# A two-block transformer kernel: four gate units become split products, and four pieces of work around them change place

## The chip, the cores and the metric

The kernel runs on one core of one Trainium2 chip. The metric is the time of one execution on the device in microseconds (us), lower is better. Engines are called PE or TensorE (matmuls; PEld is its weight load), DVE or VectorE, ACT or ScalarE, POOL or GpSimd, and SP (it issues the weight stream).

## The reference

One row batch of 256 tokens by 1024 features, float32, goes through two blocks. Only the first is touched here:

```
h = rms_norm(x, g)                       # "mix" operand
u, q, kc, vc, ks, vs, kw, vw, g_nsa, g_conv, g_attn = split(h @ w_in)
conv = silu(layer_norm(depthwise_conv31(a * sigmoid(gt)))) @ pw_w      # a, gt from u
nsa  = three gated attention branches (compressed, selected, windowed), 16 heads
y    = sigmoid(g_conv) * conv + sigmoid(g_attn) * nsa
x    = x + y @ w_out
k, v = split(mem @ wkv)                  # for the cross attention that follows
x    = x + cross_attention(rms_norm(x), k, v) @ wo
x    = x + swiglu(rms_norm(x))
```

The second block (spatial gating, dilated attention, and a product-key expert layer with 16,384 experts) follows and is not touched.

## The kernel before

**The weight stream.** All weights come as units of 128 x 1024 float32 values in the order of `STAGES`. SP loads unit u into slot u % 4 of the ring `ring_raw` as soon as VectorE has finished with the unit four before. ScalarE rounds each unit to fp32r (`hi`, L1204 to L1210, tile `ring_hi`), VectorE subtracts to get the rest (`lo`, L1789 to L1793, tile `ring_lo`), and TensorE forms a single-precision product from three fp32r matmuls (`three`, L388): high by high, high by low, low by high. The activations are split in the same way into `a_hi` and `a_lo` (tile `operand_parts`), the high half by ScalarE (`operand`, L1258), the low half by VectorE (`operand_rest`, L1826). `hi_to(n)` and `lo_to(n)` split all units before unit n that are not split yet.

**Whole units.** For the units in `WHOLE` (seven even ones of the sixteen gate units) ScalarE copies the full unit into a buffer of its own, VectorE's `lo` touches one column only, and TensorE does eight float32 matmuls straight from that buffer (`project_whole`, L403; each shows as two records on L408).

**Order.** Each engine has its order written out by hand, and semaphores tie them together. The parts that matter here, in time:

1. The first memory units (`xk`, six units, L517 to L531), the input's norm (`norm(N_MIX)`), a small product `brow` for the bucket biases, and then the mix operand. On VectorE it is made in four pairs of chunks (L1860 to L1864): `gained` writes two normed chunks, ScalarE rounds them, `operand_rest` writes the low halves. `project_two` (L450) uses the chunks as they come.
2. The units for conv, keys, queries and values. VectorE fills its time with the 240 taps of the depthwise convolution (`some_taps`, L1888; the products are L1883).
3. The attention of 16 heads in eight pairs. On TensorE (L654 to L663) pair p has the transposes of head 2p, the scores of pair p + 1, half of gate unit 2p + 1, the transposes of head 2p + 1, the other half, the values, and gate unit 2p + 2 (`gate_slot`). On VectorE (L1973 to L1991) it has `nsa_bias` for the two heads of the next pair, two taps between, a `lo_to`, three taps, `nsa_scale` and `nsa_weigh` of the next even head, three taps, the same for the odd head (of which POOL does the larger part, L1130 to L1140, except for head 15), another `lo_to`, and four taps. After the loop stand `operand_rest(O_XV)` (the low halves of the memory rows, tile `mem2`), the remaining taps and the column sum of the convolution.
4. On TensorE the last two memory units (`xkb`), which need that operand, and eight units of memory values (`xv`, `row_unit`, L468). Between them stand the two small products of the layer norm: the sum (L673) and the variance (L678). Behind the variance follow, one after the other, a square root on ScalarE, a reciprocal and eight products on VectorE (L2011), eight silus on ScalarE (L1420), and their split (L1428, L2022) as the operand of the output units `pwout`. Ring units are split in between.
5. On ScalarE the gate sigmoids (L1405, L1407) stand around the copies of the two memory units.

Of the kernel before, what the change touches and what calls it, by code (L numbers as in the profile page):

```python
# [31 lines left out]
RING = 4  # L32
# [37 lines left out]
def build(nc, stream, xT_d, memT_d, cols_d, dw_d, onehot_d, relb_d, pos_d, w1_d, w2_d, ident_d, iota_d,  # L70
          lnv_d, rope_d, wsT_d, bs_d, lc_d, skT_d, fg_d, out_d):
    ctx = ExitStack()
    with ctx:
# [237 lines left out]

        WHOLE = [U["gattn"] + n for n in range(2, 16, 2)]
        RAW = 2
# [59 lines left out]
        def _(pe):  # L373
# [145 lines left out]
            for n in range(6):  # L519
                if n < RAW:  # L520
                    project_raw(n, 4 + cj % 4, ("xk", n))
                else:
                    project_cols(U["xk"] + n, 4 + cj % 4, ("xk", n), O_MEM if n == RAW else None, last=n == 5)
                cj += 1
                if n == 4:
                    pe.wait_ge(onehot_in, 32)
                    take(2, "brow")
                    pe.matmul(bank[2][0:NH, :], relb[0:32], onehot[0:32], start=True, stop=True).then_inc(brow_done, 1)
                if n == 3:
                    pe.wait_ge(init, 2)  # L530
                    norm(N_MIX)  # L531

# [134 lines left out]
            for half in range(2):  # L667
                for t in range(TT):
                    take(2 + 2 * half + t, (f"xv{half}", t))
            row_unit(U["xv"], 0, 2)  # L670
            pe.wait_ge(csum_done, 1)
            drained(0)
            pe.matmul(bank[0][:, 0:S], ones[:], csum, start=True, stop=True).then_inc(conv_sum, 1)  # L673
            row_unit(U["xv"], 1, 2)
            take(1, "cvar")
# [3 lines left out]
            m.then_inc(conv_var, 1)  # L679
            row_unit(U["xv"], 2, 2)  # L680
            row_unit(U["xv"], 3, 2)
            for j in range(4):
# [518 lines left out]
        def _(act):  # L1201
# [56 lines left out]
            def operand(k, source, ready):  # L1258

                hi_to(FIRST_USE[k] + RING - 2)  # L1260
                for c in range(KC):
                    if c < KC - 1:
                        act.wait_ge(opnd_used, RELEASED[k] + c + 1)
                    else:
                        act.wait_ge(unit_done, FIRST_USE[k])
                    ready(c)
                    act.activation(a_hi[:, c, :], source(c), ACT.Copy).then_inc(opnd_hi, 1)
                hi_to(FIRST_USE[k] + RING - 1)
# [15 lines left out]
            for j in range(6):  # L1284
                if j == 5:
                    normed_operand(O_MIX, 0)
                if j == 1:
                    act.wait_ge(x_in, 16)
                    act.activation(sq, xT, ACT.Square).then_inc(norm_sq, 1)
                copy_cols("xk", j, kx[:, j, :])  # L1290
                if j == 4:
                    act.wait_ge(brow_done, 1)
                    act.activation(brow[0:NH, S:2 * S], bank[2][0:NH, 0:S], ACT.Copy, scale=-1.0).then_inc(bank_free[2], 1)
                if j == 3:
                    act.wait_ge(init, 2)
                    sqrt_ahead()
                    norm(N_MIX)
# [105 lines left out]
            hi_to(U["xkb"] + RING)  # L1403
            emptied(act, ("gate", 15))
            act.activation(gatt, gatt, ACT.Sigmoid).then_inc(gate_sig, 1)  # L1405
            copy_cols("xkb", 0, kx[:, 6, :])
            act.activation(gcon, gcon, ACT.Sigmoid).then_inc(gate_sig, 1)  # L1407
            copy_cols("xkb", 1, kx[:, 7, :])
            hi_to(U["xv"] + RING)
            hi_to(U["xv"] + 1 + RING)  # L1410
            for c in range(KC):
# [374 lines left out]
        def _(dve):  # L1786
# [73 lines left out]
            for c in range(0, KC, 2):  # L1860
                gained(G_MIX, hf, (c, c + 1))
                operand_rest(O_MIX, lambda c: hf[:, c, :], (c, c + 1))
                if c == 0:
                    lo_to(U["uconv"] + 2)  # L1864
            dve.wait_ge(init, 3)
# [107 lines left out]
            for pair in range(NH // 2):  # L1973
# [6 lines left out]
                if pair + 1 < NH // 2:  # L1980
                    nsa_scale(2 * pair + 2)
                    nsa_weigh(2 * pair + 2)
                some_taps(3)
                if pair + 1 < NH // 2:
# [7 lines left out]

            operand_rest(O_XV, lambda c: mem2[:, c, :])
            lo_to(U["xkb"] + RING)
# [608 lines left out]
```

## Time and profile before

| | |
|---|---|
| median of 3 runs | 1525.25 us (1524.53 to 1525.26) |
| the profiled execution's own time | 1524.18 us |
| its span | 1522.4 us |
| mean granted TensorE clock | 0.998 |
| TensorE busy | 1507.1 us, 99% of the span |
| VectorE busy | 1138.5 us, 75% |
| ScalarE busy | 919.0 us, 60% |
| mean DMA rate | 169 GB/s |

Busy times are sums over the whole span; the change touches the stretch from 20 to 280 us. A duration in a row runs from an instruction's start to its end, and neighbours on one engine overlap a little, so the distance from start to start is often shorter. An idle time in square brackets stands before the instruction and names what ended it.

### The profile page before, as it was taken

The numbers are of one execution on the slowest core, as the hardware profiler recorded it, in microseconds if no ns is written. First come the engines' busy times: TensorE is split into PE (matmuls) and PEld (weight loads), VectorE is DVE, ScalarE is ACT, GpSimd is POOL, SyncE is SP. The second block draws the span as 40 slices with busy tenths as digits, with TensorE's granted clock in tenths as the row PEclk, the third lists the DMA queues.
The fourth block names the chain that finished last, engine by engine and source line by source line (L and its number), as shares of the span: only waits on it lengthen the run. The fifth ranks groups of instructions, "written<-read, shape, count | busy, mean of one in ns | idle before, by whom it ended". The sixth has DMA issues, their size and how long they took to land.

```text
span 1522.4 us, 30070 instructions
## 1 busy us (share of the span) xinstructions
PE 1507.1 (99%) x10162; PEld 1375.7 (90%) x10162; DVE 1138.5 (75%) x2396; ACT 919.0 (60%) x1834; POOL 287.5 (19%) x358
## 2 busy tenths in 40 slices
PE   9999998999999999999999999999999999999998
PEld 8998887999999998889999999999998888888886
DVE  5899998764666566878999976888887666666665
ACT  6546787554644446755565566888886555555554
POOL 2011330000100000000000006999994000000000
PEclk9999999999999999999999999999999999999999
DMA  7573433543565554443555555444444555555553
GB/s 245 206 257 111 150 111 135 187 163 123 182 195 180 181 184 150 161 139 112 169 190 180 172 200 167 139 141 149 139 140 164 193 193 193 193 193 193 193 193 110
DMA packets 71151, 257.81 MB, mean 169 GB/s; under 512 B 8305, under 2 KB 8513, under 8 KB 70817
## 3 DMA queue, kind: packets, MB, share of 16 engines
q1 hardware_dynamic: 68112, 246.97, 48.8%
q0 software_dynamic: 2960, 9.86, 2.0%
q8 instruction: 42, 0.69, 0.2%
q14 instruction: 37, 0.30, 0.1%
HBM read 254.67 MB, written 1.08 MB: 168 GB/s over the span
## 4 chain that ended last, share of the span: by engine, by line
PE 91%; DVE 5%; ACT 2%; issue 1%; DMA 0%; POOL 0%; DVEq 0%; SPq 0%; ACTq 0%; POOLq 0%
PE bank L389 14%; PE bank L390 14%; PE bank L391 14%; PE bank L396 8%; PE bank L1052 8%; PE bank L1054 8%; PE bank L1053 8%; PE bank L398 4%; PE bank L1025 4%; PE bank L480 1%; PE bank L482 1%; PE bank L481 1%; DVE ring_lo L1792 1%; DVE arena L1883 1%; PE bank L408 1%; PE bank L496 1%
## 5 line engine op out<-in xcount | busy, mean ns | idle before, releaser
L1792 DVE TENSOR_TENSOR ring_lo<-ring_raw,ring_hi 128x1024 fp32r<-128x1024 f32 x458 | 559.6, 1226 | 201.5 <-ACT ring_hi L1210 198.6
L1210 ACT ACTIVATE ring_hi<-ring_raw 128x1024 fp32r<-128x1024 f32 (+1 forms) x460 | 480.5, 1047 | 73.8 <-PE bank L391 59.7
L389 PE MATMUL bank<-operand_parts,ring_hi 128*128 128x256 f32 x1616 | 464.0, 287 | 5.1 <-DVE operand_parts L1831 3.8
L390 PE MATMUL bank<-operand_parts,ring_hi 128*128 128x256 f32 x1616 | 457.8, 283 | 0.0
L391 PE MATMUL bank<-operand_parts,ring_lo 128*128 128x256 f32 x1616 | 457.7, 283 | 0.0
L389 PEld LDWEIGHTS bank<-operand_parts,ring_hi 128*128 128x128 f32 x1616 | 310.4, 192 | 11.6 <-issue 6.6
L390 PEld LDWEIGHTS bank<-operand_parts,ring_hi 128*128 128x128 f32 x1616 | 310.6, 192 | 0.4
L391 PEld LDWEIGHTS bank<-operand_parts,ring_lo 128*128 128x128 f32 x1616 | 310.5, 192 | 0.0
L1193 POOL TENSOR_SCALAR onehots<-iota_k,routeT 128x128 f32<-128x128 f32 x256 | 226.7, 901 | 206.4 <-ACT routeT L1678 194.2
L1052 PE MATMUL bank<-ring_hi,hidden_hi 128*128 128x512 f32 x512 | 199.4, 389 | 1.5 <-DVE hidden_lo L2465 1.5
L1054 PE MATMUL bank<-ring_hi,hidden_lo 128*128 128x512 f32 x512 | 199.2, 389 | 0.0
L1053 PE MATMUL bank<-ring_lo,hidden_hi 128*128 128x512 f32 x512 | 199.2, 389 | 0.0
L396 PE MATMUL bank<-operand_parts,ring_hi 128*128 128x512 f32 x512 | 186.8, 405 | 0.0
L1688 ACT ACTIVATE hidden_hi<-arena 128x256 fp32r (+1 forms) x128 | 53.5, 418 | 173.0 <-PE bank L1054 171.0
L398 PE MATMUL bank<-operand_parts,ring_lo 128*128 128x256 f32 x512 | 143.0, 279 | 0.0
L2465 DVE TENSOR_TENSOR hidden_lo<-arena,hidden_hi 128x256 fp32r<-128x256 f32 x128 | 54.5, 426 | 85.0 <-ACT hidden_hi L1688 84.6
L1052 PEld LDWEIGHTS bank<-ring_hi,hidden_hi 128*128 128x128 f32 x512 | 96.1, 188 | 22.2 <-DVE hidden_lo L2465 1.5
L1053 PEld LDWEIGHTS bank<-ring_lo,hidden_hi 128*128 128x128 f32 x512 | 96.1, 188 | 20.0
L1054 PEld LDWEIGHTS bank<-ring_hi,hidden_lo 128*128 128x128 f32 x512 | 96.1, 188 | 19.8
L396 PEld LDWEIGHTS bank<-operand_parts,ring_hi 128*128 128x128 f32 x512 | 96.3, 188 | 19.6
L1883 DVE SCALAR_TENSOR_TENSOR arena<-arena 128x256 f32<-128x256 f32 x240 | 104.0, 496 | 0.2
L398 PEld LDWEIGHTS bank<-operand_parts,ring_lo 128*128 128x128 f32 x512 | 96.7, 189 | 0.0
(326 smaller groups left out, 2081.6 us busy)
## 6 DMA issues: line engine op xcount, KB each, us to landing
ring_raw<-in_stream SPq DMA_DIRECT2D x467, 512.0 KB, 3.5
arena<-bias_rows POOLq DMA_DIRECT2D x8, 384.0 KB, 4.9
arena<-in_memT SPq DMA_DIRECT2D x2, 512.0 KB, 4.9
arena<-in_xT POOLq DMA_DIRECT2D x1, 1024.0 KB, 5.6
arena<-in_w POOLq DMA_DIRECT2D x2, 512.0 KB, 10.5
arena<-in_memT POOLq DMA_DIRECT2D x1, 1024.0 KB, 5.3
out_rows<-arena SPq DMA_DIRECT2D x4, 256.0 KB, 2.0
arena<-arena POOLq DMA_DIRECT2D x4, 128.0 KB, 4.6
```

The lines of the kernel that those rows point to most:

```text
L389: pe.matmul(out, wh, xh, start=start, stop=False, **kw)
L390: pe.matmul(out, wh, xl, start=False, stop=False, **kw)
L391: return pe.matmul(out, wl, xh, start=False, stop=stop, **kw)
L396: pe.matmul(bank[b][:, :], w_hi[:, slot, c0], a_parts[:, c, :, :].rearrange("p a s -> p (a s)"), start=start, stop=False, skip_group_check ...
L398: return pe.matmul(bank[b][:, 0:S], w_lo[:, slot, c0], a_hi[:, c, :], start=False, stop=stop, skip_group_check=True)
L1052: pe.matmul(o, h_hi[:, par, t0], w_hi[:, slot, n0], start=False, stop=False, skip_group_check=True)
L1053: pe.matmul(o, h_hi[:, par, t0], w_lo[:, slot, n0], start=False, stop=False, skip_group_check=True)
L1054: return pe.matmul(o, h_lo[:, par, t0], w_hi[:, slot, n0], start=False, stop=last, skip_group_check=True)
L1193: ins = pool.tensor_scalar(hot[:, q, j, :], iota_k[:], routeT[:, 1, token], None, ALU.is_equal)
L1210: act.activation(dst, raw[:, slot, 0:n], ACT.Copy).then_inc(hi_ready, 1)
L1792: dve.tensor_tensor(w_lo[:, slot, 0:n], raw[:, slot, 0:n], (raw if n == 1 else w_hi)[:, slot, 0:n].bitcast(F32), ALU.subtract)\
L1883: dve.scalar_tensor_tensor(cacc[:, c, :], vconv[:, c, k:k + S], dw[:, c, k:k + 1], cacc[:, c, :], ALU.mult, ALU.add)\
```

## The change

- `WHOLE` keeps gate units 4, 8 and 12. Units 2, 6, 10 and 14 become ordinary split units.
- TensorE: the `brow` product stands behind the norm of unit 3 and ahead of unit 4. The sum product stands behind value unit 1 instead of 0, and the variance behind value unit 3 instead of 1.
- ScalarE: the square root table is asked for behind the copy of unit 2 instead of 3. In the mix operand the rounding of ring unit 8 (`hi_to(FIRST_USE[k] + RING - 1)`) stands ahead of chunk 4. The copy of memory unit 6 (`xkb` 0) stands ahead of the attention gates' sigmoid, and the conv gates' sigmoid stands behind the copy of memory unit 7 and one ring unit.
- VectorE: in the mix operand ring unit 8 is also split behind chunks 4 and 5, ahead of chunks 6 and 7. `operand_rest(O_XV)` stands behind the first three of the last pair's ten taps.

```diff
--- before.py
+++ after.py
@@ -309,7 +309,7 @@
 
         (O_MEM, O_MIX, O_XV, O_CONV, O_Y, O_X, O_XO, O_FFN, O_2, O_MIX2, O_PEER, O_EXP) = range(12)
 
-        WHOLE = [U["gattn"] + n for n in range(2, 16, 2)]
+        WHOLE = [U["gattn"] + n for n in (4, 8, 12)]
         RAW = 2
         FIRST_USE = [U[n] for n in ("xk", "uconv", "xkb", "pwout", "pwout", "xq", "xo", "ffn", "va", "wout2", "wq2", "expert_u")]
         FROM_PSUM = (O_Y, O_XO, O_MIX2)
@@ -522,13 +522,12 @@
                 else:
                     project_cols(U["xk"] + n, 4 + cj % 4, ("xk", n), O_MEM if n == RAW else None, last=n == 5)
                 cj += 1
-                if n == 4:
+                if n == 3:
+                    pe.wait_ge(init, 2)
+                    norm(N_MIX)
                     pe.wait_ge(onehot_in, 32)
                     take(2, "brow")
                     pe.matmul(bank[2][0:NH, :], relb[0:32], onehot[0:32], start=True, stop=True).then_inc(brow_done, 1)
-                if n == 3:
-                    pe.wait_ge(init, 2)
-                    norm(N_MIX)
 
             for n in range(2):
                 take(4 + (cj + n) % 4, ("uconv", n))
@@ -668,17 +667,17 @@
                 for t in range(TT):
                     take(2 + 2 * half + t, (f"xv{half}", t))
             row_unit(U["xv"], 0, 2)
+            row_unit(U["xv"], 1, 2)
             pe.wait_ge(csum_done, 1)
             drained(0)
             pe.matmul(bank[0][:, 0:S], ones[:], csum, start=True, stop=True).then_inc(conv_sum, 1)
-            row_unit(U["xv"], 1, 2)
+            row_unit(U["xv"], 2, 2)
+            row_unit(U["xv"], 3, 2)
             take(1, "cvar")
             for c in range(KC):
                 pe.wait_ge(conv_sq, c + 1)
                 m = pe.matmul(bank[1][:, 0:S], ones[:], hf[:, c, :], start=c == 0, stop=c == KC - 1)
             m.then_inc(conv_var, 1)
-            row_unit(U["xv"], 2, 2)
-            row_unit(U["xv"], 3, 2)
             for j in range(4):
                 row_unit(U["xv"] + 4, j, 4)
 
@@ -1263,6 +1262,8 @@
                         act.wait_ge(opnd_used, RELEASED[k] + c + 1)
                     else:
                         act.wait_ge(unit_done, FIRST_USE[k])
+                    if k == O_MIX and c == KC // 2:
+                        hi_to(FIRST_USE[k] + RING - 1)
                     ready(c)
                     act.activation(a_hi[:, c, :], source(c), ACT.Copy).then_inc(opnd_hi, 1)
                 hi_to(FIRST_USE[k] + RING - 1)
@@ -1288,12 +1289,13 @@
                     act.wait_ge(x_in, 16)
                     act.activation(sq, xT, ACT.Square).then_inc(norm_sq, 1)
                 copy_cols("xk", j, kx[:, j, :])
+                if j == 2:
+                    act.wait_ge(init, 2)
+                    sqrt_ahead()
                 if j == 4:
                     act.wait_ge(brow_done, 1)
                     act.activation(brow[0:NH, S:2 * S], bank[2][0:NH, 0:S], ACT.Copy, scale=-1.0).then_inc(bank_free[2], 1)
                 if j == 3:
-                    act.wait_ge(init, 2)
-                    sqrt_ahead()
                     norm(N_MIX)
             act.wait_ge(consts_in, 48)
 
@@ -1402,11 +1404,11 @@
             nsa_out(NH // 2 - 1)
             hi_to(U["xkb"] + RING)
             emptied(act, ("gate", 15))
+            copy_cols("xkb", 0, kx[:, 6, :])
             act.activation(gatt, gatt, ACT.Sigmoid).then_inc(gate_sig, 1)
-            copy_cols("xkb", 0, kx[:, 6, :])
-            act.activation(gcon, gcon, ACT.Sigmoid).then_inc(gate_sig, 1)
             copy_cols("xkb", 1, kx[:, 7, :])
             hi_to(U["xv"] + RING)
+            act.activation(gcon, gcon, ACT.Sigmoid).then_inc(gate_sig, 1)
             hi_to(U["xv"] + 1 + RING)
             for c in range(KC):
                 act.wait_ge(conv_cent, c + 1)
@@ -1860,8 +1862,8 @@
             for c in range(0, KC, 2):
                 gained(G_MIX, hf, (c, c + 1))
                 operand_rest(O_MIX, lambda c: hf[:, c, :], (c, c + 1))
-                if c == 0:
-                    lo_to(U["uconv"] + 2)
+                if c % 4 == 0:
+                    lo_to(U["uconv"] + 2 + c // 4)
             dve.wait_ge(init, 3)
             dve.wait_ge(brow_out, 16)
 
@@ -1980,6 +1982,8 @@
                 if pair + 1 < NH // 2:
                     nsa_scale(2 * pair + 2)
                     nsa_weigh(2 * pair + 2)
+                if pair + 1 == NH // 2:
+                    operand_rest(O_XV, lambda c: mem2[:, c, :])
                 some_taps(3)
                 if pair + 1 < NH // 2:
                     nsa_scale(2 * pair + 3)
@@ -1990,7 +1994,6 @@
                     lo_to(U["gattn"] + 2 * pair + 2 + RING)
                 some_taps(4)
 
-            operand_rest(O_XV, lambda c: mem2[:, c, :])
             lo_to(U["xkb"] + RING)
             some_taps(KC * (CONV_W - 1))
             dve.wait_ge(csum_seq, 5)
```

## Rows read from the trace of the kernel before

**Rows 1.** The page, busy time, share of the span and instructions of TensorE.

```profile
PE 1507.1 (99%) x10162; PEld 1375.7 (90%) x10162; DVE 1138.5 (75%) x2396; ACT 919.0 (60%) x1834; POOL 287.5 (19%) x358
```

**Rows 2.** View of waits, 150 to 251 us: who waited for whom, total, times, longest.

```profile
PE bank L389 <- DVE operand_parts L1831: 3.8, 1, 3.8
...
DVE row_scale L1932 <- ACT arena L1352: 0.7, 2, 0.4
```

**Rows 3.** Windows: stretch, length, then busy us and instructions per engine, PEclk, DMA.

```profile
36.40:123.06 86.66, 86.66 (x722) 86.53 (x724) 80.36 (x141) 44.33 (x63) 6.56 (x11) 1.00 0.67 223
150.00:238.40 88.40, 88.25 (x684) 73.67 (x681) 86.70 (x363) 72.61 (x243) 26.00 (x35) 1.00 0.42 141
243.50:247.00 3.50, 3.50 (x20) 3.50 (x19) 3.50 (x9) 0.21 (x1) 0.00 (x0) 0.51 0.06 15
259.77:276.30 16.53, 16.53 (x75) 13.69 (x74) 13.01 (x18) 11.89 (x22) 0.00 (x0) 1.00 0.35 119
```

**Rows 4.** Chain that ended last, 178 to 186 us: start, us, what.

```profile
180.42 3.65 PE bank L408 x16
```

**Rows 5.** Timeline of the attention: start, us, engine, line, operation, tiles, count.

```profile
215.33 0.15 DVE L1792 TENSOR_TENSOR ring_lo<-ring_raw 128x1 fp32r<-128x1 f32 x1
...
220.75 1.21 DVE L1792 TENSOR_TENSOR ring_lo<-ring_raw,ring_hi 128x1024 fp32r<-128x1024 f32 x1
...
208.44 2.91 POOL L1139 TENSOR_SCALAR arena<-arena,row_scale 128x15 f32<-128x15 f32 x4 [6.46 <-DVE row_scale L1933]
...
211.75 0.49 PE L594 MATMUL bank<-ident,arena 128*128 128x128 f32 x3
```

**Rows 6.** Timeline, end of the attention and memory rows, VectorE and TensorE.

```profile
232.74 1.29 DVE L1943 TENSOR_SCALAR arena<-arena,row_scale 128x128 f32<-128x128 f32 x6
...
237.79 4.05 DVE L1883 SCALAR_TENSOR_TENSOR arena<-arena 128x256 f32<-128x256 f32 x10
241.75 2.78 DVE L1831 TENSOR_TENSOR operand_parts<-arena,operand_parts 128x256 fp32r<-128x256 f32 x8
...
234.09 0.55 PE L594 MATMUL bank<-ident,arena 128*128 128x128 f32 x3
...
242.32 0.36 PE L389 MATMUL bank<-operand_parts,ring_hi 128*128 128x256 f32 x1 [3.83 <-DVE operand_parts L1831]
```

**Rows 7.** Timeline, memory units 0 and 1 to value rows, ScalarE and TensorE.

```profile
240.25 1.28 ACT L1405 ACT_TABLE_LOAD   x1
...
246.79 0.38 ACT L1232 ACTIVATE arena<-bank 128x256 f32<-128x256 f32 x1 [3.33 <-PE bank L391]
247.07 1.91 ACT L1407 ACTIVATE arena<-arena 128x2048 f32<-128x2048 f32 x1
...
249.82 0.38 ACT L1232 ACTIVATE arena<-bank 128x256 f32<-128x256 f32 x1
...
250.46 0.47 PE L480 MATMUL bank<-ring_hi,operand_parts 128*128 128x512 f32 x1 [0.68 <-ACT arena L1232]
```

**Rows 8.** Timeline, from the variance to the operand of the output products.

```profile
256.51 3.61 PE L678 MATMUL bank<-arena,ones_mean 128*128 128x256 f32 x16
...
262.95 1.06 ACT L1210 ACTIVATE ring_hi<-ring_raw 128x1024 fp32r<-128x1024 f32 x1 [2.32 <-PE bank L482]
...
265.33 3.31 ACT L1420 ACTIVATE arena<-arena 128x256 f32<-128x256 f32 x8
...
263.67 3.25 DVE L2011 SCALAR_TENSOR_TENSOR arena<-arena,std 128x256 f32<-128x256 f32 x8
...
277.53 1.43 DVE L2022 TENSOR_TENSOR operand_parts<-arena,operand_parts 128x256 fp32r<-128x256 f32 x4
```

**Rows 9.** Timeline, last operand chunks of the mixer's input, VectorE and TensorE.

```profile
33.78 0.82 DVE L1831 TENSOR_TENSOR operand_parts<-arena,operand_parts 128x256 fp32r<-128x256 f32 x2 [0.15 <-ACT operand_parts L1267]
...
34.26 0.38 PE L389 MATMUL bank<-operand_parts,ring_hi 128*128 128x256 f32 x1
...
36.40 0.39 PE L389 MATMUL bank<-operand_parts,ring_hi 128*128 128x256 f32 x1 [0.41 <-DVE ring_lo L1792]
```

## The prediction

> **What bounds the kernel now.** I read the engine shares first. TensorE is busy for 99% of the span [rows 1], so a microsecond counts only if it is TensorE work or a TensorE wait. I then read the waits of 150 to 251 us, the stretch of the attention, the gates and the start of the values [rows 2]. TensorE's largest is 3.8 us, for the low halves of the memory rows that VectorE writes. The windows come next [rows 3]. From 150.0 to 238.4 TensorE is busy for 88.25 us of 88.40, but VectorE for 86.70: VectorE has only 1.7 us to spare, so two engines set the pace there. In 243.5 to 247.0 the granted clock is 0.51, the lower of the two levels, right after the 3.83 us in which TensorE stood still [rows 6]; after the 0.68 us before 250.46 [rows 7] it did not fall. 3.5 us at half clock cost 1.75 us.
>
> **Gate units 2, 6, 10 and 14 become split products.** A whole unit takes 3.65 us on TensorE [rows 4]. A split one takes 86.66 / 30 = 2.89 us: the window holds 722 matmuls, 30 units of 24 and two of a neighbour [rows 3]. TensorE sheds 4 x 0.76 = 3.0 us. ScalarE's rounding is the same size either way. VectorE now has to write the whole low half: 1.21 us instead of 0.15 [rows 5], four times 1.06 = 4.24 us, ahead of pair 0's scores and inside pairs 1, 3 and 5.
>
> Is that hidden? Behind each such subtraction queue the taps, the row scales and the weighing. The row scale releases POOL, whose four multiplications release TensorE's transposes of the odd head. POOL ends at 208.44 + 2.91 = 211.35, TensorE transposes at 211.75 [rows 5]: 0.4 us of slack in a pair, against 1.06 added. For heads 14 and 15 there is none: VectorE weighs until 232.74 + 1.29 = 234.03 and TensorE goes at 234.09 [rows 6]. So VectorE's delay reaches TensorE. It can shrink by the waits VectorE has itself: 0.7 us in the two listed [rows 2], at most 1.7 us if all its idle time went [rows 3]. The delay is between 4.24 - 1.7 = 2.5 and 4.24 us; I take 4.2 - 0.7 = 3.5 us, since the listed waits are the ones a late VectorE drops, and the rest are hand-over gaps. TensorE's 3.0 us become waits inside the pairs.
>
> **Memory rows split ahead of the last taps.** Before, ten taps (4.05 us) stand between the last ring unit and the eight subtractions [rows 6]; now three do, so the subtractions move up by 7 x 0.405 = 2.8 us. With the 3.5 us, the first memory product starts at 242.32 - 2.8 + 3.5 = 243.0: +0.7 us. TensorE, free at 238.5 before, is free at 242.0, so it stands still for 1.0 us instead of 3.83, less than any stop that cost the clock, and I take the clock as staying up. The column sum's input also comes 3.5 us later, and TensorE asks for that sum one value unit (2.75 us) and the 0.5 us found below later. The 0.2 us left over I take as slack, since no wait for the sum shows among the waits [rows 2].
>
> **The copy ahead of the sigmoid.** ScalarE used the 3.83 us for the sigmoid table (1.28 us) and the first sigmoid [rows 7]. Now the copy of memory unit 0 stands ahead, and it waits for that unit: 243.0 + 2.89 + 0.1 = 246.0. Then copy 0.28, table load 1.29 (240.25 to 241.54), the sigmoid, one ring rounding and the second copy's start (2.75 us from 247.07 to 249.82), and 0.64 us to TensorE's first value product (249.82 to 250.46) [rows 7]: 246.0 + 0.28 + 1.29 + 2.75 + 0.64 = 250.96. The second sigmoid leaves this path, but the first takes its place with a table load on top. From first memory product to first value product: 7.96 us instead of 8.14, where full clock gives 1.5 and the load takes 1.3: -0.2 us. TensorE ends unit 1 at 248.8 and waits 2.2 us instead of 0.68. If the load were still hidden this would be 1.3 us less.
>
> The load's price can be set against a rule. The trace has 1.29 us from the load's start to the sigmoid's [rows 7]. The Trainium skill (ScalarE: Activation LUTs, What ACT_TABLE_LOAD costs) adds a drain of about 1.38 us to each switch of set, 2.66 us in all. By it this step would be +1.2 us instead of -0.2 and the sum below 6.7. The row shows no drain, and I go by the row.
>
> **Sum and variance later in TensorE's order.** The sum moves behind one value unit, the variance behind two. A value unit takes 16.53 / 6 = 2.75 us [rows 3], so the variance starts 5.5 us later after the first value product. What follows is serial: the root on ScalarE, the reciprocal, eight products from 263.67, eight silus from 265.33, copies and ring work, the gate product, then low halves until 277.53 + 1.43 = 278.96 [rows 8]. From the variance's start at 256.51 that is 22.4 us. Beside it TensorE had 3.6 (variance) + 16.5 (six units) + 2.5 (seven chunks of the next unit) = 22.6 us: an exact cover. Now four units are left, 3.6 + 11.0 + 2.5 = 17.1 us, and the chain shows. It gets shorter in one place: ScalarE waited 2.32 us for TensorE before the rounding at 262.95, so its table load came late and the silus started 1.66 us after the products where 0.45 would do; that unit's slot is now long free, which saves 1.2 us. Chain 21.2, cover 17.1: 4.1 us of wait where there was practically none. In time: 5.5 - 1.2 - 0.1 (slack) = +4.2 us. Bounds: 3.1 us if the chain shrinks by ScalarE's whole 2.32 us, 5.4 us if by nothing.
>
> **The start.** VectorE now does a ring unit (1.21 us in its row [rows 5], 1.14 as it overlaps its neighbour) before the last pair of operand chunks: its low halves go from 33.78 to 34.92 and TensorE's products on them from 34.26 to 35.40. What it buys is the 0.41 us wait at 36.40 [rows 9]: the twelve products left take 36.40 - 0.41 - 34.26 = 1.7 us with their drain, so the next unit starts at about 37.0: +0.6 us. TensorE is busy without a gap from there to 123.06 [rows 3], so this stays. The earlier root table and the bucket product change only the order on engines whose sum is the same: covered by the first memory units, 0 (0.4 us at most if the cover were gone).
>
> **Sum:** 0.6 + 0.7 - 0.2 + 4.2 = +5.3 us. Cross-check by TensorE's time: it sheds 3.0 work, 1.75 clock and 4.92 of waits (3.83, 0.68, 0.41), together 9.7; it gains waits of 6.5 in the pairs (3.5 late instead of 3.0 early), 1.0, 2.2, 4.1 and 1.1 at the start, 14.9. Net 5.2. The profiled execution took 1524.18 us (span 1522.4 and 1.8 around it), 1.07 below the median of 1525.25. The forecast is 1529.5 for a profiled execution and **1530.5** beside the median.
>
> **Rivals.**
> (a) The clock falls again. The 2.2 us before the value products lies between 0.68, which kept the clock, and 3.83, which lost it, and it follows 1.0 us of standing. Price as before, 1.75 us on the value products, all ahead of the variance: 1532.2. For it: several stops close together. Against: none is as long as the one that cost it.
> (b) VectorE's 4.24 us are hidden. Then everything up to the value products comes 3.5 us earlier: +1.8, 1527.0. For it: TensorE's queue never waits for VectorE between 165 and 234 now. Against: VectorE's 1.7 us of spare time, and 0.06 us at head 15.
> (c) The late variance is harmless: 5.3 - 4.2 = +1.1, 1526.3. It needs the chain to shrink by 4 us, and its rows are serial.
> (d) TensorE alone sets the end, the faster case. It sheds 9.7 us and what counts is how much new waiting appears: 1515.6 with none. The point is 6.6 us of new waiting for a gain of 0.2% (3.05 us, about what a measurement of this kernel can tell from no change), 9.7 for any. For it: the 99%. Against: without VectorE's delay I still count 8.4.
>
> **Chances.** Forecast 0.60, its own range 1528.7 to 1532.0 (delay 2.5 to 4.24, chain 3.1 to 5.4, ends not all together). (a) 0.14, (b) 0.14, (c) 0.06, (d) 0.06. (b) and (c) are inside 0.2%; (a) and nearly all of the forecast are above: slower 0.75, same 0.19, faster 0.06. The range goes from 1526.0, which takes in (c) and (b), to 1533.0, past (a).
>
> **What would show it.** In the profile after: no half clock at the memory products; VectorE busy nearly without a gap from 150 to 240 and TensorE's odd transposes waiting for POOL; first memory product near 243.6 (243.0 and the start's 0.6); a table load between the two copies and TensorE waiting some 2 us for ScalarE ahead of the value products; variance near 263 us; some 4 us of TensorE waits, for ring low halves and operand low halves, between 267 and 285. I am wrong if VectorE's delay at head 15 is under 2 us, or if TensorE passes from values to the first output unit without waits.

## The result, and the profile after

The changed kernel takes 1530.45 us (median of 6 runs, 1529.69 to 1531.47), the kernel before 1524.52 beside it (6 runs, 1524.04 to 1525.26): ratio 1.0038, 95% interval 1.0028 to 1.0048. It is slower by more than 0.2%. The profiled execution took 1529.69 us with a span of 1527.9 at clock 1.000, 5.5 us more than the profiled span of before. The six executions fall into two groups of three: spans of 1527.9 (clock 1.000) and of 1529.3 to 1529.7 (0.998 to 0.999). Two executions of the experiments below ran in a far slower state (1636.98 us in e10, 8469.86 us in e6) and are left out of every figure.

In what follows a stop is a stretch in which TensorE stands still between two matmuls, the memory products are those of the two `xkb` units, and the value rows or value products those of the eight `xv` units.

From the page of the changed kernel, the engines' busy times and the shares of the chain that ended last; VectorE's share of that chain is 13%.

```profile
PE 1505.9 (99%) x10194; PEld 1373.0 (90%) x10194; DVE 1141.8 (75%) x2396; ACT 918.9 (60%) x1834; POOL 287.5 (19%) x358
...
PE 83%; DVE 13%; ACT 2%; issue 1%; DMA 1%; POOL 0%; DVEq 0%; SPq 0%; ACTq 0%
```

TensorE is still at 99% [rows 1]. What differs is whom it waits for. View of waits, changed kernel, 0 to 300 us (line waited for: total, times, longest); line numbers are 2 to 3 off those of before, so L1794 is the ring's low half, L1833 and L2025 are operand low halves, L1945 the weighing, L593 the transposes.

```profile
PE bank L593 <- DVE arena L1945: 2.4, 4, 1.3
PE bank L480 <- ACT arena L1231: 2.3, 1, 2.3
PE bank L389 <- DVE operand_parts L1833: 2.2, 2, 1.2
PE bank L480 <- DVE ring_lo L1794: 2.2, 2, 1.2
PE bank L389 <- DVE ring_lo L1794: 1.2, 2, 0.9
PE bank L593 <- POOL arena L1138: 1.1, 5, 0.2
...
PE bank L389 <- DVE operand_parts L2025: 0.5, 1, 0.5
```

Before, there were three of these waits behind the first 30 us: 3.83, 0.68 and 0.41 us [rows 6, 7, 9]. The lines above have seventeen, 11.9 us together, none above 2.3. The windows of the changed kernel (columns as in rows 3) show the same by stretch:

```profile
36.40:123.06 86.66, 86.66 (x725) 86.66 (x724) 79.34 (x140) 44.78 (x64) 6.56 (x11) 1.00 0.68 217
150.00:240.00 90.00, 86.33 (x702) 71.94 (x698) 88.99 (x359) 70.56 (x236) 26.55 (x35) 1.00 0.41 133
243.50:247.00 3.50, 3.50 (x29) 3.50 (x30) 3.50 (x11) 0.98 (x3) 0.00 (x0) 1.00 0.33 130
```

From 150 to 240 VectorE is busy for 88.99 us of 90.00, and TensorE, which was idle for 0.15 us up to 238.4 before [rows 3], is idle for 3.67. The memory products run at full clock (1.00 where it was 0.51).

The timeline at the end of the attention, VectorE, then TensorE, to be set beside rows 5 and 6:

```profile
236.65 1.29 DVE L1945 TENSOR_SCALAR arena<-arena,row_scale 128x128 f32<-128x128 f32 x6
...
240.57 1.22 DVE L1794 TENSOR_TENSOR ring_lo<-ring_raw,ring_hi 128x1024 fp32r<-128x1024 f32 x1
241.70 1.27 DVE L1885 SCALAR_TENSOR_TENSOR arena<-arena 128x256 f32<-128x256 f32 x3
242.89 2.77 DVE L1833 TENSOR_TENSOR operand_parts<-arena,operand_parts 128x256 fp32r<-128x256 f32 x8
...
202.75 0.55 PE L593 MATMUL bank<-ident,arena 128*128 128x128 f32 x3 [0.21 <-POOL arena L1138]
...
237.99 0.55 PE L593 MATMUL bank<-ident,arena 128*128 128x128 f32 x3 [0.18 <-DVE arena L1945]
...
243.46 0.36 PE L389 MATMUL bank<-operand_parts,ring_hi 128*128 128x256 f32 x1 [1.06 <-DVE operand_parts L1833]
```

The transposes of head 15 start at 237.99 instead of 234.09 and the first memory product at 243.46 instead of 242.32 [rows 6]. The transposes of five odd heads now wait for POOL, 0.2 us each. The timeline from there to the value rows, ScalarE and TensorE (before: rows 7):

```profile
246.66 0.38 ACT L1231 ACTIVATE arena<-bank 128x256 f32<-128x256 f32 x1 [2.52 <-PE bank L391]
247.07 1.28 ACT L1408 ACT_TABLE_LOAD   x1
248.36 1.92 ACT L1408 ACTIVATE arena<-arena 128x2048 f32<-128x2048 f32 x1
250.18 1.04 ACT L1209 ACTIVATE ring_hi<-ring_raw 128x1024 fp32r<-128x1024 f32 x1
251.12 0.36 ACT L1231 ACTIVATE arena<-bank 128x256 f32<-128x256 f32 x1
...
251.75 0.47 PE L480 MATMUL bank<-ring_hi,operand_parts 128*128 128x512 f32 x1 [2.30 <-ACT arena L1231]
```

The table load stands between the two copies, and TensorE waits 2.30 us for the second. Last the timeline from the variance to the first output units: TensorE, then ScalarE, VectorE, and TensorE's stops (before: rows 8, and none of these stops).

```profile
263.21 3.61 PE L679 MATMUL bank<-arena,ones_mean 128*128 128x256 f32 x16
...
266.87 0.47 ACT L1418 ACTIVATE std<-bank,eps 128x256 f32<-128x256 f32 x1 [3.50 <-PE bank L679]
...
270.88 3.31 ACT L1422 ACTIVATE arena<-arena 128x256 f32<-128x256 f32 x8 [1.29 <-DVE arena L2014]
...
267.44 1.75 DVE L1815 RECIPROCAL std<-std 128x256 f32<-128x256 f32 x1 [5.64 <-ACT std L1418]
...
270.37 3.25 DVE L2014 SCALAR_TENSOR_TENSOR arena<-arena,std 128x256 f32<-128x256 f32 x8
...
283.10 1.42 DVE L2025 TENSOR_TENSOR operand_parts<-arena,operand_parts 128x256 fp32r<-128x256 f32 x4
...
270.51 0.50 PE L480 MATMUL bank<-ring_hi,operand_parts 128*128 128x512 f32 x1 [0.95 <-DVE ring_lo L1794]
...
274.81 0.50 PE L480 MATMUL bank<-ring_hi,operand_parts 128*128 128x512 f32 x1 [1.25 <-DVE ring_lo L1794]
...
281.43 0.39 PE L389 MATMUL bank<-operand_parts,ring_hi 128*128 128x256 f32 x1 [0.87 <-DVE ring_lo L1794]
...
283.57 0.39 PE L389 MATMUL bank<-operand_parts,ring_hi 128*128 128x256 f32 x1 [0.45 <-DVE operand_parts L2025]
```

VectorE stands 5.64 us waiting for the root of the late variance, and the low halves of the ring queue behind the reciprocal. TensorE stops four times, 3.52 us together.

### The profile page after: what moved, and what is told of

Read it like the earlier page. It is cut to its first block, busy times and chain, and to the rows that moved or that the text cites. A ratio compares the mean times of both kernels' runs of the same rounds, so it can differ in the third digit from the quotient of the medians.

```text
span 1527.9 us, 30134 instructions
## 1 busy us (share of the span) xinstructions
PE 1505.9 (99%) x10194; PEld 1373.0 (90%) x10194; DVE 1141.8 (75%) x2396; ACT 918.9 (60%) x1834; POOL 287.5 (19%) x358
## 4 chain that ended last, share of the span: by engine, by line
PE 83%; DVE 13%; ACT 2%; issue 1%; DMA 1%; POOL 0%; DVEq 0%; SPq 0%; ACTq 0%
PE bank L389 12%; PE bank L390 12%; PE bank L391 12%; PE bank L396 8%; PE bank L1051 8%; PE bank L1053 8%; PE bank L1052 8%; DVE arena L1885 5%; PE bank L398 4%; PE bank L1024 4%; DVE ring_lo L1794 4%; PE bank L480 2%; PE bank L482 1%; PE bank L481 1%; DVE arena L1912 1%
## 5 line engine op out<-in xcount | busy, mean ns | idle before, releaser
L1794 DVE TENSOR_TENSOR ring_lo<-ring_raw,ring_hi 128x1024 fp32r<-128x1024 f32 x462 | 564.1, 1225 | 202.6 <-ACT ring_hi L1209 200.3
L389 PE MATMUL bank<-operand_parts,ring_hi 128*128 128x256 f32 x1648 | 472.6, 287 | 4.4 <-DVE operand_parts L1833 2.2
L390 PE MATMUL bank<-operand_parts,ring_hi 128*128 128x256 f32 x1648 | 466.1, 283 | 0.0
L391 PE MATMUL bank<-operand_parts,ring_lo 128*128 128x256 f32 x1648 | 466.0, 283 | 0.0
L389 PEld LDWEIGHTS bank<-operand_parts,ring_hi 128*128 128x128 f32 x1648 | 315.8, 192 | 12.5 <-issue 6.2
L390 PEld LDWEIGHTS bank<-operand_parts,ring_hi 128*128 128x128 f32 x1648 | 316.0, 192 | 0.3
L391 PEld LDWEIGHTS bank<-operand_parts,ring_lo 128*128 128x128 f32 x1648 | 315.9, 192 | 0.0
L398 PE MATMUL bank<-operand_parts,ring_lo 128*128 128x256 f32 x512 | 143.0, 279 | 0.0
L396 PEld LDWEIGHTS bank<-operand_parts,ring_hi 128*128 128x128 f32 x512 | 96.3, 188 | 19.6
L398 PEld LDWEIGHTS bank<-operand_parts,ring_lo 128*128 128x128 f32 x512 | 96.7, 189 | 0.0
```

The lines of the kernel that those rows point to most:

```text
L389: pe.matmul(out, wh, xh, start=start, stop=False, **kw)
L390: pe.matmul(out, wh, xl, start=False, stop=False, **kw)
L391: return pe.matmul(out, wl, xh, start=False, stop=stop, **kw)
L396: pe.matmul(bank[b][:, :], w_hi[:, slot, c0], a_parts[:, c, :, :].rearrange("p a s -> p (a s)"), start=start, stop=False, skip_group_check ...
L398: return pe.matmul(bank[b][:, 0:S], w_lo[:, slot, c0], a_hi[:, c, :], start=False, stop=stop, skip_group_check=True)
L1794: dve.tensor_tensor(w_lo[:, slot, 0:n], raw[:, slot, 0:n], (raw if n == 1 else w_hi)[:, slot, 0:n].bitcast(F32), ALU.subtract)\
```

## The experiments

Each was timed in 5 rounds against the kernel before on the same chip (medians there 1524.54 to 1524.93). "Span" is that of the profiled execution, with its mean clock; where the executions form two groups the text below gives both. A mean clock of 0.999 alone does not tell the groups apart (e8 has it at its lowest span, 1518.5), so they are told by their spans. e8, e11 and e12 ran on three different chips, so the few tenths between them are less certain than a difference from the kernel before. The twelve in one table, then what each tells.

| kernel | median us | ratio, 95% interval | span, clock |
|---|---|---|---|
| e1_order_back | 1527.17 | 1.0013 (1.0003 to 1.0022) | 1525.4, 0.998 |
| e2_order_alone | 1528.70 | 1.0025 (1.0016 to 1.0034) | 1527.9, 0.997 |
| e3_whole_alone | 1527.90 | 1.0022 (1.0013 to 1.0031) | 1525.7, 0.998 |
| e4_rows_alone | 1520.93 | 0.9975 (0.9965 to 0.9985) | 1518.9, 0.999 |
| e5_copies_alone | 1526.61 | 1.0010 (1.0002 to 1.0019) | 1525.4, 0.997 |
| e6_start_back | 1531.07 | 1.0038 (1.0025 to 1.0051) | 1529.6, 0.999 |
| e7_whole_back | 1526.62 | 1.0015 (1.0006 to 1.0023) | 1524.6, 1.000 |
| e8_rows_copies | 1520.63 | 0.9974 (0.9964 to 0.9984) | 1518.6, 1.000 |
| e9_stop_filled | 1529.76 | 1.0036 (1.0022 to 1.0049) | 1527.9, 0.999 |
| e10_before_filled | 1524.00 | 0.9994 (0.9985 to 1.0003) | 1520.9, 1.000 |
| e11_rows_earlier | 1520.83 | 0.9977 (0.9967 to 0.9987) | 1518.8, 1.000 |
| e12_start_only | 1520.98 | 0.9979 (0.9970 to 0.9988) | 1519.6, 0.999 |

**The order of sum and variance.** e1 is the changed kernel with the old order, e2 the kernel before with the new one.

```diff
 # e1, against the changed kernel
             row_unit(U["xv"], 0, 2)
-            row_unit(U["xv"], 1, 2)
             pe.wait_ge(csum_done, 1)
...
-            row_unit(U["xv"], 2, 2)
-            row_unit(U["xv"], 3, 2)
+            row_unit(U["xv"], 1, 2)
             take(1, "cvar")
...
             m.then_inc(conv_var, 1)
+            row_unit(U["xv"], 2, 2)
+            row_unit(U["xv"], 3, 2)
```

> The changed kernel with the sum and the variance back in their old places (behind value units 0 and 1). Theory: the late variance costs 4.2 us (5.5 of delay less 1.2 that the chain behind it gets shorter), so this lands 1.3 us above the kernel before, at about 1525.8, and the waits for ring low halves and operand low halves between 267 and 285 us go. Rival (the late variance is harmless, the loss lies in the attention): no change from 1530.5.

> The kernel before with only the sum and the variance moved (behind value units 1 and 3). Theory: +4.2 us, about 1528.7, in waits of TensorE behind the variance. Rival (the order only hurts when VectorE is late): 0, 1524.5.

Two of e1's executions had clock 1.000 and spans of 1523.6, 4.3 below the changed kernel's 1527.9, and its timeline has no stop behind the first value product. The profiled one, span 1525.4, had the clock fall at the value rows (window, columns as before), and so, by their spans of 1525.1 and more, had seven others:

```profile
253.00:256.50 3.50, 3.50 (x12) 2.74 (x10) 2.78 (x4) 1.71 (x2) 0.00 (x0) 0.56 0.16 32
```

So e1's median is 1.4 us above its expectation. e2's fastest executions have a span of 1526.6, 4.2 above the profiled 1522.4 of before (its median is 3.8 above). Its timeline has the changed kernel's four stops, to 0.03 us, although VectorE is not late here and the wait at the first value product is the 0.68 us of before:

```profile
270.45 0.50 PE L480 MATMUL bank<-ring_hi,operand_parts 128*128 128x512 f32 x1 [0.95 <-DVE ring_lo L1792]
274.75 0.50 PE L480 MATMUL bank<-ring_hi,operand_parts 128*128 128x512 f32 x1 [1.28 <-DVE ring_lo L1792]
281.36 0.39 PE L389 MATMUL bank<-operand_parts,ring_hi 128*128 128x256 f32 x1 [0.88 <-DVE ring_lo L1792]
283.50 0.39 PE L389 MATMUL bank<-operand_parts,ring_hi 128*128 128x256 f32 x1 [0.45 <-DVE operand_parts L2022]
```

The order costs 4.2 to 4.3 us, and nothing else in the change is needed for it. Rival (c) is out.

**The whole units.** e3 is the kernel before with `WHOLE` cut to units 4, 8 and 12, e7 the changed kernel with all seven.

```diff
-        WHOLE = [U["gattn"] + n for n in range(2, 16, 2)]
+        WHOLE = [U["gattn"] + n for n in (4, 8, 12)]
```

> The kernel before with only gate units 2, 6, 10 and 14 turned into split ones. Theory: VectorE sets the pace of the attention, its 4.24 us of subtractions less 0.7 us of waits arrive at head 15: +3.5 us, about 1528.0, although TensorE has 3.0 us less work. Rival (TensorE sets the pace): up to -3.0 us in the pairs, then a longer wait for the memory rows, 1524.5 or below.

> The changed kernel with all seven whole units kept. Theory: VectorE loses 4.24 us of work, gets back 0.7 us of waits: everything from head 15 on comes 3.4 us earlier, about 1527.1, with the waits for weighed heads and POOL gone. Rival (the attention is made up for by the early memory rows): under 1 us.

Spans: 3.3 above before (e3), 3.3 below the changed kernel (e7, 1524.6 in five of its executions). The timelines of e3 and, behind it, e7, TensorE:

```profile
237.37 0.55 PE L594 MATMUL bank<-ident,arena 128*128 128x128 f32 x3 [0.20 <-DVE arena L1943]
```

```profile
240.08 0.36 PE L389 MATMUL bank<-operand_parts,ring_hi 128*128 128x256 f32 x1 [1.06 <-DVE operand_parts L1833]
```

Head 15 is 3.28 us later than in rows 6 with fewer microseconds of TensorE work ahead of it, and with the whole units back the first memory product is 3.38 us earlier. VectorE sets the pace here; rivals (b) and (d) are out. e3's median is 3.0 above before, less than its expectation by 0.5. The other side of the account is VectorE's, over the same stretch of work in both kernels: windows of the kernel before and, behind it, the changed one, up to head 15's transposes.

```profile
147.00:234.09 87.09, 86.94 (x674) 72.87 (x672) 85.39 (x360) 71.07 (x239) 28.97 (x40) 1.00 0.41 137
```

```profile
147.55:237.99 90.44, 86.77 (x704) 72.14 (x703) 89.43 (x360) 70.96 (x239) 28.97 (x40) 1.00 0.41 132
```

VectorE is busy for 4.04 us more (89.43 against 85.39), and its idle time falls from 1.70 to 1.01 us: 4.04 - 0.69 = 3.35 us, which is what head 15 is later by.

**The memory rows and the copies.** e4 moves `operand_rest(O_XV)` alone, e5 the two copies and the two sigmoids alone, e8 moves the rows and gives ScalarE an order that neither kernel has.

```diff
 # e8, against the kernel before (with e4's edit of operand_rest)
             act.activation(gatt, gatt, ACT.Sigmoid).then_inc(gate_sig, 1)
             copy_cols("xkb", 0, kx[:, 6, :])
-            act.activation(gcon, gcon, ACT.Sigmoid).then_inc(gate_sig, 1)
             copy_cols("xkb", 1, kx[:, 7, :])
             hi_to(U["xv"] + RING)
+            act.activation(gcon, gcon, ACT.Sigmoid).then_inc(gate_sig, 1)
```

> The kernel before with only the low halves of the memory rows ahead of seven taps. Theory: the first memory product 2.8 us earlier (239.5), the 3.83 us stop shrinks to 1.0 and the granted clock stays at its upper level, which is worth 1.6 us more; ScalarE's first sigmoid then holds the first copy until 243.5, so the value products start 3.4 us earlier, at 247.1: about 1521.2. Rival (the taps and the column sum are what is late, so the gain is given back at the sum): 1524.

> The kernel before with only ScalarE's order around the memory copies changed (copy of memory unit 0 ahead of the first sigmoid, second sigmoid behind the second copy). Theory: the sigmoid table and the first sigmoid move out of TensorE's 3.83 us stop onto the path to the value products: +1.3 us, about 1525.8. Rivals: the second sigmoid leaves the path and nothing takes its place, -1.9 us at most (limited to -0.7 by the wait there now); by the rule of the ScalarE page, that a load costs a drain of 1.38 us besides, +2.7 us.

> A mend: the kernel before with the memory rows early, and on ScalarE the first sigmoid in its old place, then both copies, then the second sigmoid. Theory: the value products start 4.4 us earlier than before (246.0), TensorE then waits 0.5 us for the column sum: about 1520.5, 0.6 below the early rows alone. Rival: the column sum and the variance chain take the copies' gain away, no difference from the early rows alone.

e4, timeline and window at the memory products: they start 2.84 us earlier than in rows 6 (ten taps less three are 7 x 0.405 = 2.84) at full clock, and TensorE then waits 1.56 us for the copy.

```profile
239.48 0.36 PE L389 MATMUL bank<-operand_parts,ring_hi 128*128 128x256 f32 x1 [1.06 <-DVE operand_parts L1831]
...
247.02 0.47 PE L480 MATMUL bank<-ring_hi,operand_parts 128*128 128x512 f32 x1 [1.56 <-ACT arena L1232]
```

```profile
239.50:243.00 3.50, 3.50 (x29) 3.50 (x30) 3.50 (x11) 3.47 (x4) 0.00 (x0) 1.00 0.37 142
```

e5's two groups: three spans of 1523.6 to 1523.7 (1.2 above before, 1.3 expected) and eight of 1524.7 to 1525.6, which put its median 0.8 above the expectation. The profiled one is of the second group, and in it the clock falls a second time, behind the 2.30 us stop at the value rows:

```profile
250.50:254.00 3.50, 2.10 (x5) 1.71 (x6) 2.44 (x2) 3.50 (x4) 0.00 (x0) 0.72 0.11 21
```

With the rows moved and the copies in e8's order the table load is back inside TensorE's memory products (240.16) and the wait at the value rows 0.68 (e8's timeline):

```profile
240.16 1.28 ACT L1405 ACT_TABLE_LOAD   x1
...
246.12 0.47 PE L480 MATMUL bank<-ring_hi,operand_parts 128*128 128x512 f32 x1 [0.68 <-ACT arena L1232]
...
249.39 0.70 PE L673 MATMUL bank<-arena,ones_mean 128*128 128x256 f32 x2 [0.27 <-DVE arena L2000]
```

e8 beats both kernels: 4.1 us under before, 9.8 under the changed one. About 2 us of e4's and e8's gain is the clock that no longer falls: e10 below, the kernel before without its fall, has a span of 1520.9, and e4 has 1518.9. Between e8 and e4 (0.3 us) the runs do not decide.

**The rows one step earlier still.** e11 is e8 with `operand_rest(O_XV)` ahead of all ten of the pair's last taps.

```diff
+                if pair + 1 == NH // 2:
+                    operand_rest(O_XV, lambda c: mem2[:, c, :])
                 some_taps(3)
```

> e8_rows_copies with the memory rows split one step earlier, ahead of all ten last taps. TensorE's wait of 1.06 us for the rows goes, and the first memory product starts about 1.1 us earlier, near 238.4. But the taps end no earlier, and the column sum behind the value products waits for them (0.27 us now), so that the time comes back there: the gain is at most 0.3, median about 1520.3. The rival: the taps are not late, and 1.1 us are gained, 1519.5.

The first memory product starts at 238.36, 1.1 us earlier, with no wait, and then, in e11's timeline:

```profile
245.15 0.47 PE L480 MATMUL bank<-ring_hi,operand_parts 128*128 128x512 f32 x1 [0.78 <-ACT arena L1232]
249.41 0.70 PE L673 MATMUL bank<-arena,ones_mean 128*128 128x256 f32 x2 [1.26 <-DVE arena L2000]
```

The column sum starts where e8's did (249.41 and 249.39): its wait grew from 0.27 to 1.26 us and took back the whole gain, because the taps end no earlier. Span 1518.8 against 1518.6: VectorE's total up to the sum is the limit there.

**The start.** e6 takes ring unit 8 in the changed kernel back behind all chunks, e12 puts it ahead of the last pair in e8 and changes nothing else.

```diff
 # e12, against e8 (VectorE; ScalarE's hi_to ahead of chunk 4 goes with it)
-                if c == 0:
-                    lo_to(U["uconv"] + 2)
+                if c % 4 == 0:
+                    lo_to(U["uconv"] + 2 + c // 4)
```

> The changed kernel with ring unit 8 back behind all operand chunks, on ScalarE and VectorE. Theory: -0.6 us against the changed kernel, 1529.9, TensorE's 1.17 us wait for the last operand chunks gone and the 0.41 us wait for the ring unit back. Rival (anything at 35 us is made up for later): 0.

> e8_rows_copies, which never lost the clock, with ring unit 8 rounded ahead of chunk 4 and split behind chunks 4 and 5 of the mixer's input, and nothing else of the changed kernel. Theory: VectorE reaches the last chunk pair 1.1 us later, TensorE's products on it start at about 35.4 where they started at 34.2, the wait of 0.42 us for the ring's low half goes, and the next unit and everything behind it is 0.55 us later: span about 1519.2, median about 1521.2 (e8_rows_copies 1520.63). The rival: VectorE, which sets the pace in the attention, takes up the delay, because its own total is the same in both; no change.

e6 shows no gain in its median (1531.07): four executions have a clock of 0.999 and spans of 1529.0 to 1529.6, the profiled one with the fall at the value rows, and the one with clock 1.000 has 1527.5, 0.4 below the changed kernel's. Its profile hid the step too, since that execution ran 0.6 us late from the loads of the input on. e12 has no clock fall in the way. Lowest spans are 1519.0 and 1518.5, medians 1520.98 and 1520.63: +0.35 to +0.5 where 0.55 was expected, its size at the limit of what the runs tell. The profiles agree: e12's column sum is 1.04 us later than e8's (250.43 against 249.39), of which 0.56 us stand ahead of the change already (the first product on the mixer's input starts at 30.05 against 29.49), so 0.48 is left. The stop itself is the changed kernel's:

```profile
35.87 0.39 PE L389 MATMUL bank<-operand_parts,ring_hi 128*128 128x256 f32 x1 [1.17 <-DVE operand_parts L1833]
```

The earlier root table and the earlier `brow` product were not tested alone. The first product on the mixer's input starts at 29.62 us in the changed kernel and at 29.57 before, so up to there they cost at most 0.05 us in these two profiles.

**The clock.** e9 and e10 add float32 matmuls of a tile of ones, whose result nobody reads: nine in the changed kernel's stop at the value rows, fourteen in the stop of the kernel before at the memory products. They are no part of the computation. The diff is e10's; in e9 `busy(9)` stands behind the two memory units instead.

```diff
+            def busy(n):
+                drained(7)
+                for _ in range(n):
+                    pe.matmul(bank[7][:, 0:P], ones[:], ones[:], start=True, stop=True)
+            busy(14)
             for n in range(2):
                 project_cols(U["xkb"] + n, 4 + n, ("xkb", n), O_XV if n == 0 else None)
```

> The changed kernel, with nine idle 128x128 float32 matmuls of a tile of ones (about 2.1 us, from the 0.228 us records of float32 matmuls, an estimate) put between memory unit 1 and the value rows, where TensorE stands for 2.30 us. They add work that is no part of the computation and end before the wait does. If the two groups of executions of the changed kernel (spans 1527.9 at clock 1.000 and about 1529.5 at 0.998 to 0.999) come from this stop, the clock no longer falls in any execution: every run has a span near 1527.9, and the median is about 1529.7, 0.7 below the changed kernel's. The rival: the clock falls for another reason, and two groups remain.

> The kernel before, with fourteen idle 128x128 float32 matmuls (about 3.2 us) put ahead of the first memory product, where TensorE stands for 3.83 us. If the half clock in the stretch after that stop comes from the stop, there is none now; the first memory product still starts at about 242.3, and the span falls by about 1.5, to about 1521.0 (the one execution of the kernel before at clock 1.000 had 1521.0); median about 1523.3. The rival: the clock falls for another reason, and nothing changes.

e10, timeline and window: the idle products fill the stop, the first memory product starts at 242.21 (242.32 before), and the 3.5 us that ran at 0.51 [rows 3] run at full clock.

```profile
238.96 3.39 PE L669 MATMUL bank<-ones_mean 128*128 128x128 f32 x28 [0.58 <-ACT arena L1380]
```

```profile
243.50:247.00 3.50, 3.50 (x32) 3.50 (x31) 3.50 (x8) 1.64 (x2) 0.00 (x0) 1.00 0.10 19
```

Its span is 1520.9 in the median of its executions, where the kernel before has 1522.9 beside it (17 of 19 between 1522.5 and 1524.0): the stop, not the products behind it, costs the clock. In the time of an execution less of it arrives (1524.00, 0.75 below before), because the time around the span is 2.0 to 3.6 us in e10 and 1.8 in most executions of the others; why, no run here tells. e9's five executions have spans of 1527.9 to 1528.4: none lies at 1529.3 to 1529.7, where half of the changed kernel's lie, about 1.6 us higher. Five are few, so that the idle products keep the clock is shown more firmly by e10 than by e9.

## Why the prediction was right

The forecast was 1530.5 beside the median, 1530.45 was measured. Step by step, positions in the profiled execution:

| step | predicted | measured |
|---|---|---|
| start | +0.6 | +0.55 (150.45 to 150.99 and 156.25 to 156.80, units after the mixer's last chunks); 0.35 to 0.5 (e12) |
| VectorE's delay at head 15 | +3.5 | 237.99 - 234.09 - 0.55 = +3.35; e3 3.28, e7 3.3 |
| rows ahead of seven taps | -2.8 | -2.84 (e4) |
| first memory product | 243.6 | 243.46 |
| to the first value product | 7.96 us | 8.29 us |
| order of sum and variance | +4.2 | +4.3 (e1), +4.2 (e2) |
| span | +5.3 | +5.5 |

- *The bound.* Right: TensorE sheds work and VectorE cannot hand it the operands in time. The delay is 3.35 us where 3.5 was taken. The reasoning holds too: VectorE dropped 0.69 us of its own waits, where 0.7 was subtracted; what it has to do more is 4.04 us and not 4.24.
- *The copies.* The mechanism was right, the size off by 0.33: 8.29 us instead of 7.96 from the first memory product to the first value product, so the step is +0.15 and not -0.2. The working let the first copy start 2.99 us after the first memory product and the load follow it by 0.28; they are 3.20 (246.66 - 243.46) and 0.41 (247.07 - 246.66). The 2.89 us of a unit run from start to start, but the copy waits for the end of the last product, whose record starts at 246.28 and lasts 0.28: 246.56, and 0.10 to the copy. And the table load does not overlap the copy ahead of it, which lasts 0.38, as two activations would. e10 shows the stretch at full clock in the old order, 249.02 - 242.21 = 6.81 us: against that the new order costs 1.5 us, which the gain of the clock covers.
- *The load's price.* 247.07 to 248.36 is 1.29 us from load to sigmoid, on the path now, as in rows 7. The drain of 1.38 us that the Trainium skill (ScalarE: Activation LUTs, What ACT_TABLE_LOAD costs) adds does not show: by it TensorE's wait would have been near 3.7 us, and it is 2.30.
- *The order.* The chain from the variance's start (263.21) to the last low halves (283.10 + 1.42 = 284.52) is 21.3 us where 21.2 was worked out, and the silus start 0.51 us behind the first product (270.88 - 270.37; 0.45 in the working). The stops in the view sum to 3.52 us, not 4.1; the last section says where the rest is.
- *The clock, rival (a).* Half right. The forecast took it as staying up. At the memory products it does, in the profile of every kernel with a stop of 1.06 us there. At the value rows it fell, by their spans, in three of six executions, those at 1529.3 to 1529.7, at a cost of about 1.6 us (1.75 in the rival). No profile of these three exists; that the fall is at the value rows is taken from the profiles of e1, e5 and e6, which have the same 2.30 us stop and show it there, and from e9. So the forecast's 1530.5 and the median agree partly by luck: executions without a fall took 1529.7, which is the forecast for a profiled execution (1529.5) and 0.2, and those with one 1531.1 to 1531.5. The base was luck as well: the 5.3 us were added to a median of 1525.25, and the kernel before had 1524.52 beside the changed one. From median to median the change costs 5.9 us, 0.6 more than the sum; from profile to profile, where the changed kernel has no fall, it costs 5.5. The chance of 0.14 was too low: the prediction had only a stop of 0.68 and one of 3.83 to go by, and 2.2 lies between them.
- *The ledger by TensorE's time.* It named 6.5 us of waits in the pairs. By the timelines it is 5.7. The work shed is mis-sized: 3.65 us was the time of sixteen records, but in the attention the next instruction starts 3.56 us behind a whole unit's start (180.35 to 183.91 in the kernel before) and 2.98 us behind a split one's (183.01 to 185.99 in the changed one). Four units shed 2.3 us and not 3.0, and with the 3.35 us of delay that is 5.7. TensorE's idle time from 150 to 240 is 3.67 us, 3.52 more than before. Nine stops each hide some 0.16 us (last section; there a record lasts 0.28 us and the next starts 0.12 later), and the transposes behind each need 0.38 us instead of 0.33 to the next start (161.21 to 161.59 against 159.81 to 160.14), 1.9 in all. Some 0.2 us were not found. The wrong size changes nothing in the forecast, because the ledger counts it once as work shed and once as a wait, and because VectorE sets the end of the stretch.
- *Rivals (b), (c), (d).* Ruled out by e3 and e7, by e1 and e2, and by the waits.

The parts add up: from e10's 1520.9 (the kernel before without its clock fall), +0.55 for the start, +3.3 for the whole units, -2.84 for the rows, +1.5 for the copies and +4.3 for the order make 1527.7; the changed kernel's undisturbed span is 1527.9. Only the early rows save time. The copies' reordering moved a table load out of a wait and onto the path, the variance lost its cover, and the other two load VectorE where it has nothing to spare. The terms are differences between neighbouring kernels, mostly taken from positions in profiled executions, so their agreement shows that they are independent to some 0.2 us, not that each is exact to that.

## What to carry to other kernels

Before work is moved off a busy engine, look at the engine that takes it in that stretch, not in the whole span: VectorE was at 75% over the span and at 98% there, and 2.3 us of work taken from TensorE came back as 3.35 us of delay. A serial chain through several engines has a length and a cover; each unit of work put ahead of its start shortens the cover by that unit and adds the same to the chain's end, so its first instruction belongs as early as its input allows. And of a bundle of moves, test each alone: here one of five was worth 4 us, half of it the clock, and the others hid it.

## What the runs showed of the hardware

**The clock falls by chance for a stop of middling length.** After the 3.83 us stop of the kernel before, the granted clock was at its lower level of 1.2 GHz in nearly every execution (of the 91 timed beside the experiments, four had clock 1.000, with spans of 1521.0 to 1521.5, and all others have 1522.2 or more). After 2.30 us it fell, by the spans, in 3 of 6 executions of the changed kernel, 8 of 11 of e1, 8 of 11 of e5, 4 of 5 of e6 and 4 of 11 of e7; the profiles of e1, e5 and e6 show the fall, those of the changed kernel and of e7 are of executions without one. No profile after a stop of 1.06, 1.56 or 0.68 us (e4, e8) shows a fall. What decides between the two in the same kernel, no run here tells. A fall costs 1.4 to 1.8 us in the changed kernel, and 1.2 to 3.0 us in nearly all executions of the kernel before, against 1521.0; idle products in the stop prevent it (e10, and e9 as far as five executions tell). So a kernel with such a stop has two times, and a median over few runs moves between them; e1's and e6's medians misled, e1's by 1.4 us, and the spans with the mean clock beside them set that right.

**A stop costs more than its idle time.** Among the value rows a matmul's record lasts 0.39 us and the next one starts 0.23 us later. Where TensorE stops, the view counts the idle time from the end of the last record, so 0.39 - 0.23 = 0.16 us of each stop counts as busy. Four stops: 3.52 + 4 x 0.16 = 4.2 us, about what the order costs (4.2 to 4.3). Not in this sum are a slower restart (0.34 us from 270.51 to 270.85, where 0.23 is usual) and a gap of 0.12 us that the kernel before has between 275.0 and 278.5; they go in opposite directions. The Trainium skill (Perfetto Trace Analysis, Tensor Engine Instruction) says that a matmul's end in the trace is estimated and not observed. The rows here, whose records overlap by 0.16 us, are in keeping with that; no run tests it.
